# A decoder layer on eight cores: fp32r products in three terms, replaced by plain fp32 products with features on partitions

**Profiler page.** How to read it: one execution, slowest core, us unless ns; L and a number is a source line. 1 busy time by engine, 2 the same in 40 slices (tenths; PEclk the granted TensorE clock), 3 DMA queues, 4 the chain that set the end, 5 groups by cost and what they waited for, 6 DMA issues and landing times.

```text
span 325.2 us, 5266 instructions; the slowest of 8 cores (317.5 to 325.2 us)
## 1 busy us (share of the span) xinstructions
PE 293.9 (90%) x1970; PEld 231.8 (71%) x1970; DVE 262.9 (81%) x475; ACT 193.0 (59%) x322; POOL 28.9 (9%) x38
## 2 busy tenths in 40 slices
PE   0459999899999989999999999889999999999944
PEld 0459995699848985355566755557999899999822
DVE  0555697986599999898987889994378999999984
ACT  0667896972385247476589687644255466667621
POOL 2001664060010110000000000000000000000001
PEclk9969999999999999999999999999699999999995
DMA  6999999880159923999598999999968999999401
GB/s 110 255 286 336 308 347 327 286 303 2 25 192 289 317 84 124 332 329 337 199 363 269 301 322 340 320 319 353 340 243 312 313 327 321 344 344 338 196 2 33
DMA packets 13273, 85.30 MB, mean 262 GB/s; under 512 B 1532, under 2 KB 1660, under 8 KB 3904
## 3 DMA queue, kind: packets, MB, share of 16 engines
q1 hardware_dynamic: 12760, 83.83, 78.0%
q0 software_dynamic: 272, 1.05, 1.0%
q10 hardware_dynamic: 216, 0.09, 0.2%
HBM read 84.70 MB, written 0.26 MB: 261 GB/s over the span
## 4 chain that ended last, share of the span: by engine, by line
PE 40%; DVE 38%; DMA 8%; issue 5%; ACT 4%; SPq 4%; ACTq 0%; DVEq 0%
DVE wlo L1040 20%; PE bank L1181 10%; PE bank L1183 9%; PE bank L1182 9%; DMA x<-x_rows 8%; DVE taps L1145 3%; DVE conv L1154 3%; PE bank L1415 2%; ACT whi L839 2%; PE bank L1221 2%; PE bank L1200 2%; DVE work L1082 2%; PE bank L1436 2%; DVE taps L1140 1%; PE bank L1228 1%
## 5 line engine op out<-in xcount | busy, mean ns | idle before, releaser
L1040 DVE TENSOR_TENSOR wlo<-raw,whi 128x1024 fp32r<-128x1024 f32 (+2 forms) x119 | 136.6, 1189 | 19.6 <-ACT whi L839 19.1
L839 ACT ACTIVATE whi<-raw 128x1024 fp32r<-128x1024 f32 (+2 forms) x120 | 116.4, 1022 | 8.6 <-DMA raw<-panel 5.0
L1228 PE MATMUL bank<-x_t,raw 128*128 128x66 f32 x352 | 55.2, 255 | 1.2 <-DVE x_t L967 0.6
L1228 PEld LDWEIGHTS bank<-x_t,raw 128*128 128x128 f32 x352 | 52.4, 194 | 1.7 <-issue 0.8
L1181 PE MATMUL bank<-whi,xn_hi 128*128 128x256 f32 x128 | 38.1, 297 | 16.0 <-DVE wlo L1031 12.4
L1181 PEld LDWEIGHTS bank<-whi,xn_hi 128*128 128x128 f32 x128 | 25.9, 202 | 16.5 <-issue 12.4
L1182 PE MATMUL bank<-whi,xn_lo 128*128 128x256 f32 x128 | 37.6, 293 | 0.0
L1183 PE MATMUL bank<-wlo,xn_hi 128*128 128x256 f32 x128 | 37.5, 293 | 0.0
L1181 PE MATMUL bank<-whi,xo_hi 128*68 128x512 f32 (+2 forms) x96 | 36.1, 380 | 0.0
L1182 PE MATMUL bank<-whi,xo_lo 128*68 128x512 f32 (+2 forms) x96 | 34.9, 367 | 0.0
L1183 PE MATMUL bank<-wlo,xo_hi 128*68 128x512 f32 (+2 forms) x96 | 34.9, 366 | 0.0
(11 more groups left out here) (210 smaller groups left out, 549.1 us busy)
## 6 DMA issues: line engine op xcount, KB each, us to landing
raw<-panel SPq DMA_DIRECT2D x71, 1024.0 KB, 9.9
raw<-panel SPq DMA_DIRECT2D x4, 512.0 KB, 13.0
x_tok<-x SPq DMA_DIRECT2D x4, 512.0 KB, 18.5
raw<-panel SPq DMA_DIRECT2D x2, 592.0 KB, 21.4
x_feat<-x_features SPq DMA_DIRECT2D x1, 1024.0 KB, 16.6
mem_feat<-mem_features SPq DMA_DIRECT2D x1, 1024.0 KB, 18.9
mem_tok<-mem POOLq DMA_DIRECT2D x1, 1024.0 KB, 11.1
x_feat<-x_features SPq DMA_DIRECT2D x2, 256.0 KB, 8.4
```

The source lines that it names most:

```text
L839: act.activation(whi[split_at[p] % N_SPLIT][:, sl], raw[place[p]][:, sl], ACT.Copy)\
L1040: dve.tensor_tensor(wlo[at][:, sl], raw[place[p]][:, sl], whi[at][:, sl], ALU.subtract)\
L1228: return pe.matmul(ps[:, c * UPR:(c + 1) * UPR], w[:, k, c * P:(c + 1) * P], x2_t[:, k, :], start=start, stop=stop)
```

**Timings so far.**

| | before |
|---|---|
| median of 3 runs | 324.73 us (324.34 to 325.54) |
| profiled execution: span of the slowest core | 325.2 us (317.5 to 325.2 over the cores), beside timed runs of 324.34 to 325.54 |
| PE busy | 293.9 us (90%), 1970 records |
| PE weight loads busy | 231.8 us (71%) |
| DVE busy | 262.9 us (81%) |
| ACT busy | 193.0 us (59%) |
| DMA | 85.30 MB, mean 262 GB/s |
| chain that ended last | PE 40%, DVE 38%, DMA 8% |

**Task.**

```python
xn = rmsnorm(x, g_mix); proj = xn @ w_in          # x: 512 x 1024, w_in: 1024 x 6952
b_a, c_a, h_a, q, k, v, qi, ki, wi, qm, gate_logits = split(proj)
y_a = (b_a * causal_dwconv(c_a * h_a, conv_a_w)) @ w_a_out
# branch B: index score = sum over 8 heads of wi * relu(qi . ki), causal; the 128 best keys of each
# token; softmax attention with 8 heads of 64 (q, k normed by head, ALiBi)
y_b = dsa_attention(q, k, v, qi, ki, wi) @ w_b_out
km, vm = split(rmsnorm(mem, g_mem) @ w_mem_kv)    # mem: 256 x 1024, w_mem_kv: 1024 x 1024
y_m = softmax_attention(norm(qm), norm(km), vm) @ w_m_out          # 4 heads of 128
merged = sum of sigmoid(gate_i) * y_i over a, b, m
x = x + merged @ w_o
up = causal_dwconv(rmsnorm(x, g_ffn) @ w_up, conv_f_w)             # w_up: 1024 x 5632
gate, val = split(up)
return x + (silu(gate) * val) @ w_down                             # w_down: 2816 x 1024
```

**Change tried.** All products become one plain fp32 matmul; the split tiles and the work that fills them go. Panels stay 1 MB and go through one ring of nine buffers. Tokens and memory are loaded once, with features on partitions; the sums of squares of the norms are matmuls of the squared features by a column of ones, and the core's own rows are scaled by their norm factor beforehand. For c, h, b, the gates, the three output projections, w_o, w_up and w_down the 128 x 128 weight tile is the stationary side and 64 to 68 rows move (by_features); k, v, km and vm keep the token block stationary with 256 weight columns moving; q and qm keep the rows stationary with 512 columns moving. The results of by_features have features on partitions, so the transposes behind them go.

```diff
-N_RAW, N_SPLIT = 4, 4
+N_RAW = 9
 ...
+    add(("consts",), ("features", 0), ("features", 1), ("norm", 0), ("rows",), ("norm", 1), ("norm", TB),
+        ("features", 2), ("row scale",), ("features", 3), ("norm", 2), ("norm", 3), ("copy factors",), ("causal",))
 ...
+    place = {p: n % N_RAW for n, p in enumerate(panels)}
+    before = {p: panels[n - N_RAW] for n, p in enumerate(panels) if n >= N_RAW}
 ...
+            for p in panels:
+                if p in before:
+                    wait_used(before[p])
+                if p[0] == "x":
+                    for i in (2 * p[1], 2 * p[1] + 1):
+                        sp.dma_start(block_features(i), x_features[:, i, :, :]).then_inc(feat_landed[i], 16)
+                    if p[1] == 0:
+                        sp.dma_start(row_feat[:, :, :], row_features).then_inc(rows_landed, 16)
+                elif p[0] == "mem":
+                    sp.dma_start(raw[place[p]][:, :], mem_features).then_inc(mem_landed, 16)
+                else:
+                    sp.dma_start(weights(p), source[p]).then_inc(raw_landed[place[p]], 16)
 ...
-                elif kind == "split low":
-                    p = step[1]
-                    for piece in range(2):
-                        if piece_engine[2 * p + piece] == "dve":
-                            sl = piece_slice(p, piece)
-                            at = split_at[p] % N_SPLIT
-                            dve.wait_ge(hi_done, hi_upto(p, piece))
-                            dve.tensor_tensor(wlo[at][:, sl], raw[place[p]][:, sl], whi[at][:, sl], ALU.subtract)\
-                               .then_inc(lo_done["dve"], 1)
 ...
-                        dve.wait_ge(feat_hi, features_before(g) + k + 1)
-                        dve.scalar_tensor_tensor(lo[:, k, :], feat[:, k, :], col(g0 + k), hi[:, k, :], ALU.mult,
-                                                 ALU.subtract).then_inc(feat_lo, 1)
 ...
+                    i = step[1]
+                    dest, g0 = (xg[:, i, :, :], G0) if i < TB else (memg[:, i - TB - 1, :, :], G0 + KD)
+                    dve.wait_ge(feat_landed[i] if i < TB else mem_landed, 16)
+                    dve.tensor_tensor(dest, block_features(i), cst[:, g0:g0 + KD].unsqueeze(2).to_broadcast([P, KD, P]),
+                                      ALU.mult).then_inc(gained, 1)
 ...
+                    dve.tensor_tensor(xo[:, :, :], row_g[:, :, :],
+                                      t_bank[n % 2][:, 0:R].unsqueeze(1).to_broadcast([P, KD, R]), ALU.mult)\
+                       .then_inc(xo_done, 1)
 ...
-            def product(o, a, b, start, stop):
-
-                pe.matmul(o, a[0], b[0], start=start, stop=False)
-                pe.matmul(o, a[1], b[0], start=False, stop=False)
-                return pe.matmul(o, a[0], b[1], start=False, stop=stop)
 ...
-            def own_rows(ps, cols, a, p, ready=None, start=True, stop=True, ks=None):
-
-                w = split_panel(p)
 ...
-                        ready(k)
-                    last = product(ps[0:a[0].shape[2], cols], [h[:, k, :] for h in a], [h[:, k, :] for h in w],
-                                   start and k == 0, stop and k == k_in - 1)
+            def by_features(o, w, tiles, rhs):
+
+
+                n = rhs[0].shape[1]
+                for c in range(tiles):
+                    for k in range(len(rhs)):
+                        last = pe.matmul(o[:, c * n:(c + 1) * n], w[:, k, c * P:(c + 1) * P], rhs[k], start=k == 0,
+                                         stop=k == len(rhs) - 1)
                 return last
 ...
-            def up_pair(ps, tb, j, part):
 ...
-                for q in range(KD // 2):
-                    k = part * KD // 2 + q
-                    gate_tile(ps, j, part, 2 * q, q == 0, False)
-                    pe.matmul(tb[0:UPR, 0:COLS], x2_hi[:, k, :], w[0][:, k, :], start=k == 0, stop=False)
-                    gate = gate_tile(ps, j, part, 2 * q + 1, False, q == KD // 2 - 1)
-                    if k == KD - 1:
-                        gate.then_inc(panel_used, 1)
-                    pe.matmul(tb[0:UPR, 0:COLS], x2_lo[:, k, :], w[0][:, k, :], start=False, stop=False)
-                    last = pe.matmul(tb[0:UPR, 0:COLS], x2_hi[:, k, :], w[1][:, k, :], start=False, stop=k == KD - 1)
-                return last
 ...
+                    rows, w = (xg if kind in ("k", "v") else memg)[:, t, :, :], weights(p)
                     for k in range(KD):
 ...
-                        last = product(ps[:, part * COLS:(part + 1) * COLS],
-                                       [h[:, k, t * P:(t + 1) * P] for h in src], [h[:, k, :] for h in w], k == 0,
-                                       k == KD - 1)
 ...
+                        last = pe.matmul(ps[:, part * COLS:(part + 1) * COLS], rows[:, k, :], w[:, k, :], start=k == 0,
+                                         stop=k == KD - 1)
+                    bank_done = part == 1
+                elif kind == "qi":
+                    wait_panel(pe, key)
+                    w = weights(key)
+                    pe.wait_ge(xo_done, 1)
+                    for h in range(4):
+                        for k in range(KD):
+                            last = pe.matmul(ps[0:ID, h * A:(h + 1) * A], w[:, k, h * ID:(h + 1) * ID], own(A)[k],
+                                             start=k == 0, stop=k == KD - 1)
+                    if key[1] == 1:
+                        for k in range(KD):
 ...
+                        last = pe.matmul(ps[0:ID, :], w[:, k, 4 * ID:5 * ID], xg[:, :, k, :], start=k == 0, stop=k == KD - 1)
+                elif kind in ("q", "qm"):
+                    wait_panel(pe, (kind, part))
+                    w = weights((kind, part))
+                    for k in range(4):
+                        last = pe.matmul(ps[0:A, :], own(A)[4 * part + k], w[:, k, :], start=(part, k) == (0, 0),
+                                         stop=(part, k) == (1, 3))
+                    bank_done, panel_end = part == 1, True
 ...
+                elif kind in ("c", "h", "b") or kind[0] == "g":
+                    p = (kind, 2 * key[1] + part if kind[0] == "g" else part)
+                    cols = R if kind in ("c", "h") else A
+                    wait_panel(pe, p)
+                    last = by_features(ps[:, part * 2 * cols:(part + 1) * 2 * cols], weights(p), 2, own(cols))
 ...
-                    last = own_rows(ps, slice(0, 512), y, panel_at[kind, key[1]])
 ...
+                    last = by_features(ps, weights(key), 4, [y[:, k, :] for k in range(4)])
 ...
-                    else:
-                        last = own_rows(ps, slice(0, 512), m, p, start=part == 0, stop=part == 1)
+                    wait_panel(pe, key)
+                    pe.wait_ge(merged_done, 4)
+                    last = by_features(ps, weights(key), 2, [merged[:, k, :] for k in range(KD)])
 ...
+                    last = by_features(ps[:, part * 2 * A:(part + 1) * 2 * A], weights(p), 2,
+                                       [xf[:, k, :] for k in range(KD)])
 ...
-                            pe.matmul(s_bank[half][:, :], hl(k - k % 2)[:, k % 2, :], w[0][:, c, at], start=k == 0, stop=False)
-                            last = pe.matmul(s_bank[half][:, :], hl(k - k % 2)[:, k % 2, :], w[1][:, c, at], start=False,
-                                             stop=k == FT - 1)
 ...
+                        for who in ("act", "dve"):
+                            pe.wait_ge(s_free[who], score_taker.count(who))
+                    for f in range(c0 // P, (c0 + cols) // P):
+                        for c in range(2):
+                            k = k0 + c
+                            last = pe.matmul(s_bank[f // 4][:, (f % 4) * OWN:(f % 4 + 1) * OWN],
+                                             w[:, c, f * P - c0:(f + 1) * P - c0], hidden[:, k, :],
+                                             start=(k, f % 4) == (0, 0), stop=(k, f % 4) == (FT - 1, 3))
+                    last.then_inc(down_ready if k0 == FT - 2 else panel_used, 1)
```

More of the change, by code:

```diff
@@ L99, in chain @@
     def chain(key):
-        later(2, ("chain norm", key))
-        later(5 if key == ("k", 1, TB // 2 - 1) else 3 if key[0] == "km" else 4, ("turn", key))
+        later(3, ("chain norm", key))
+        later(5, ("turn", key))
     indexer = [("idx", h) for h in range(IH)]
     rounds = [("topk", r) for r in range(TOPK // 8)]
-    add(("consts",), ("features", 0), ("split first", 0), ("split first", 1), ("features", 1))
-    add(*(("split first", q) for q in range(2, 4)), ("split", 1), ("split low", 1), ("features", 2),
-        ("features", 3))
@@ L108, in plan @@
[L108 to L141, removed]
-                product("product", (kind, i, t // 2), t % 2)
[L143 to L151, removed]
-            else:
[L153 to L156, removed]
-            product("product", (kind,), i)
[L158 to L162, removed]
@@ new lines, in between @@
+    def between():
```

(196 more changed lines are left out.)

978 lines of the change are left out of this document (296 added, 682 removed).

**Forecast.** TensorE was taken to bound the kernel: products of 232, 29, 86, 21 and about 26 us make 394 us. Adding 11 for the start, about 5 for the FFN norm and 4 for the last addition and store gave 414 us, range 388 to 446.

**Effect.** The edit cost 64.5% of the run time.

The changed kernel takes 534.0 us (533.53 to 574.68, 4 runs) against 324.53 us (323.4 to 325.54): a ratio of 1.6455, 95% interval 1.6395 to 1.6515. The profiled execution spans 532.1 us on its slowest core and 528.4 us on its fastest. The highest times of this and of some later kernels are disturbed runs, with a lower clock on some cores; ratios and comparisons leave them out.

A forecast was written before the change was run, and what follows sets the result against it.

The forecast's parts named there:

- the price of the 592 narrow products behind the pause ahead of w_o: In w_o, up and down: part of 976 narrow products priced at 0.238 us each, load-bound, 232 us for all 976.
- this risk: Narrow products: the second half of the earlier kernel's burst took 2.99 us at a lower clock, against 1.90 us.
- the pauses of the FFN norm: Between w_o and w_up: the serial FFN norm was to add about 5 us to TensorE's total.
- Bound by weight loads: Products with features on partitions: 128x128 fp32 weight loads set their pace, 0.238 us each, 976 taking 232 us.
- The rival that loads hide behind the passes in long runs: Narrow products cost streaming alone, 0.115 us each, 112 us for 976; kernel near 294 us; faster given 0.03.
- The rest of the sum: TensorE's other work beside the 232 us: 29, 86, 21 and about 26 us; then waits of 11, 5 and 4 us.
- The sums of squares: Norms' sums on TensorE: 56 products at 0.172 us; with 64 index-query products, 21 us.
- The first index product: At the kernel's start: it waits for 3.1 MB and the row norm, about 17 us.
- The idle time ahead of it: Before the first index product: about 17 us, of which norm sums fill 6, so plus 11 us.
- A third reading: In k, v, km and vm before the change: three records of 0.129 us did each product's work in 0.39 us.
- Off the path: Vanished splits free VectorE and ScalarE; 81 MB at 322 GB/s need 252 us; neither was to set the time.

**Why the prediction was wrong.**

The forecast was 414 us, range 388 to 446, from a sum of TensorE's time that took all its products at full clock. Measured: 534.0 us against 324.5 us, 1.65 times.

**The step that failed is the price of the 592 narrow products behind the pause ahead of w_o.** A narrow product here loads a 128 x 128 fp32 weight tile and moves 64 to 68 columns; the sum gave all 976 of them the pace of a burst at full clock, 0.238 us. In the measured kernel TensorE waits 1.14 us for VectorE ahead of w_o, the granted clock falls from 1.00 (2.4 GHz) to 0.50 (1.2 GHz) within a few us, and it stays there to the end. The products of w_o, w_up and w_down take 0.427 us instead of 0.223 us: 592 x 0.204 = 121 us. With TensorE kept occupied through that pause and those of the FFN norm by seven useless matmuls, the kernel took 416.3 us, 118 us less, and held 1.00; with narrow matmuls as filler, 415.9 us in a single run. The fall of the clock is the main cause of the miss, and some 120 of the 210 us lost. The prediction named this risk, a burst that took 2.99 us instead of 1.90 us at a lower clock, but priced the pauses of the FFN norm at their own 5 us and had no term for the one ahead of w_o. What it should have asked is whether the work behind a pause brings the clock back.

**What keeps it low.** A stream of 66 columns held 1.00 for 107 us when unbroken, yet did not win it back in 228 us. The kernel with 128 columns in w_up and every pause left in took 429.2 us, and on each core its clock was back 3 to 6 us after w_up began. In TensorE's work the two kernels differ only in the columns that w_up moves; the weight loads were the same, and the 128-column product took no longer at full clock. TensorE's busy row reads full in all three, so it does not tell whether a stage brings the clock back; the granted clock of that stage does. The Trainium skill, page "TensorE: Matmul & The Clock Gate", Part 1, says that the throttled state is the default and activity releases it. The measured clock agrees for the stream of 128 columns, which returned to 1.00, and not for that of 66 columns, which was busy without a gap and stayed at 0.50. With the first pause alone filled the kernel took 520.8 us, so the pauses of the norm are enough.

The kernel before shows the other side. A wait of 1.41 us in its w_o, a stage of fp32r products of 512 columns, left the clock at 1.00. At the start of w_up the clock did fall, on two of eight cores, and on core 7 it was back within 7 us, while fp32r products of 256 columns ran. The change took away the wider products that stood around the narrow ones. That they protected the kernel before was not tested alone; the widened w_up points the same way.

**Bound by weight loads: right.** The prediction read 0.238 us for a product of 66 columns from a burst of 16 records, two to a product, with the burst's tail in it; in the long runs at full clock it takes 0.223 us. The rival that loads hide behind the passes in long runs (0.115 us a product, 294 us in all) fell: loads are busy for 47 to 50 us of every 50, and 128 columns cost what 66 do. The Trainium skill, page "TensorE: Matmul & The Clock Gate", section "LDWEIGHTS (loading the stationary operand)", has the load follow the columns of the stationary side, 128/1.2 = 107 ns; as an estimate that is near the 112 ns a record measured here at a clock of 1.00. At 0.50 a record took 213 ns.

**The rest of the sum: close in part by luck.** With the pauses filled the kernel took 416 us, where the sum had 414, but two of its terms missed by more than that. The narrow products were priced 976 x 0.015 = 15 us too high. The sums of squares were priced at 0.172 us a product by a row with 64 stationary columns; they have 128, and the 48 of the token and memory blocks have 19.0 us of busy time, 0.40 us each, 11 us more than priced. The first index product was expected at about 17 us and started at 27.8 us. The idle time ahead of it was nearly as priced, 12 us for 11, but the sums there took 16 us where 6 were priced. A third reading was wrong without entering the sum: three fp32r records of the kernel before were read as 0.129 us each (232 records in 30 us), an average over a stretch with other work in it. Its timeline has 24 of them in 2.83 us, 0.118 us each.

**Where the 88 us of a full-clock loss are.** The starts in two timelines, in us:

| | before | pauses filled |
|---|---|---|
| first weight product | 12.4 | 27.0 |
| w_o | 210.2 | 273.1 |
| w_up | 223.4 | 292.9 |
| end of the span | 325.2 | 413.6 |

The first weight product comes 14.6 us later, as sums of squares on TensorE and the row scale stand ahead of it. From there to w_o another 48 us go. A 1 MB panel of a core's own rows costs 12 x 0.231 = 2.77 us as three fp32r terms, 3.43 us as plain fp32 with 512 columns moving and 3.57 us as plain fp32 with 66 columns moving. So the orientation costs 4% and giving up fp32r 24%. That second step was run alone: 14 panels made plain in the kernel before cost some 9 us up to w_o and brought it to 334.6 us. The k, v, km and vm products go from three fp32r records, 3 x 0.118 = 0.354 us, to (58.1 + 30.0)/192 = 0.46 us. By these prices 20 panels from split to narrow cost 16 us, the 4 of q and qm 3 us, and 192 products 20 us, 39 of the 48. Of the other 9, 6 us are the stretch from 120.0 to 126.1 us, in which TensorE waits for the squares of the memory tokens and sums them; the rest was not separated. From w_o to w_up 7 us are lost, from w_up to the end 19 us; these were not taken apart.

**Off the path, as forecast:** the freed VectorE (263 to 110 us) and ScalarE (193 to 51 us), and the transfers, which went at 158 GB/s in the up and down stages at half clock and at 216 GB/s with the pauses filled.

**What to carry to other kernels.**

Before pricing a stage by a burst at full clock, find each wait of TensorE ahead of it and look in a trace whether work of the shape behind it has ever brought the clock back from 0.50; here products bound by their weight load did not, and waits of about 1 us cost 120 us. Where it can't be filled with real work, a few useless matmuls (seven here) or a wider moving side are cheap. Splitting a weight into fp32r terms paid here although it kept VectorE busy for 27 of 30 us, as TensorE was what was short: three terms took 2.77 us a panel and plain fp32 3.43 us.

**What the runs showed of the hardware.**

- A wait of 1.14 us in a narrow stream was followed by the fall to 1.2 GHz on all eight cores. A wait of 1.88 us, followed by sums of 2 moving columns and then by 256-column products, brought a fall too, and it healed within 7 us. A wait of 1.41 us in a stage of fp32r products of 512 columns brought none.
- At 1.2 GHz a 66-column plain fp32 product took 0.427 us, at 2.4 GHz 0.223 us; at 2.4 GHz 64, 66 and 128 columns cost the same within 1%.
- The clock row of the trace reads 1.00 from the start, yet the sums of squares of the second pair of token blocks run at 0.214 us a record:

```profile
20.91 6.93 PE L916 MATMUL bank<-ones,squares 128*128 128x2 f32 x32
27.77 9.47 PE L837 MATMUL bank<-xo,raw 128*32 128x66 f32 x128
```

From 20.91 to 27.77 us 32 records start, the pace of 0.50 elsewhere in this kernel. The same kind of record stands 10 to 11 times in a us from 122 to 124 us, but 11 times in the two us from 22 to 24, and the index products behind it go from 12 or 13 records a us to 22 at 32 us. Ahead of the first recorded change this row can't be trusted; the pace of records of one shape can. Part of the 14.6 us at the start is then a matter of the clock: as an estimate, the 64 records of token blocks there took 0.214 us instead of the 0.11 us that a load of 128 columns took at 1.00, 6 to 7 us in all.
